# Output projection, residual, router and expert lists of a row tile, interleaved with the attention units of later row tiles

### What is the reference?

```python
h = rms_norm(x, norm_attn_g)
proj = h @ w_in
a_out = head_rms_norm(diff_attention(q, k, v, table, lam), diff_norm_g) * (1 - lam_init)
m_out = head_rms_norm(mlstm_chunkwise(mq, mk, mv, log_i, log_f), mlstm_norm_g) * o_gate
x = x + concat(a_out, m_out) @ w_out                  # output projection, residual
h2 = rms_norm(x, norm_ffn_g)
logits = h2 @ router_w + router_b                     # router, 32 experts
top_val, top_idx = top_k(logits, 4)
gates = softmax(top_val)                              # a row goes to 4 experts
x = x + sum over the row's experts e of gates[e] * expert(e, h2)
out = rms_norm(x, final_norm_g)
```

### Which lines change?

The order of the work is changed on every engine. Row tile t's output projection (now two halves of 512 columns), its residual, norm, router and list work are put between the attention units of tiles t+2 to t+4; the parts of the last tiles follow the attention. All TensorE results of that stretch other than logits and the values' product take turns in three PSUM banks (4, 5, 7). The sum of squares of the residual row moves from VectorE to ScalarE. The counting of rows uses a running sum of the earlier tiles' masks, in place of one product for each earlier tile. The residual rows are added in place, in three buffers instead of eight, and the first gather's row numbers are copied earlier in VectorE's list. The loads of the biases and of the rows for the residual are issued earlier. The core of the diff (the old functions that it replaces are in the listing above):

```diff
-        x1 = kn(pairB[:, :])
-        h2 = kn(unit10[:, 0:2048], 2)
-        h2T = [kn(unit10[:, 2048 + 1024 * i:3072 + 1024 * i]) for i in range(2)]
-        x_again = kn(unit[1][:, 0:2048], 2)
-        b_gu_rows = unit[1][0:N_EXP, 2048:4096]
+        x1 = kn(pairB[:, 0:3072], 3)
+        x1_sq = pairB[:, 3072:4096]
+        h2 = kn(pairA[:, 4096:6144], 2)
+        h2T = [kn(pairA[:, 6144 + 1024 * i:7168 + 1024 * i]) for i in range(2)]
+        b_gu_rows = pairA[0:N_EXP, 4096:6144]
         chosen = scratch[:, :].rearrange("p (t c e) -> p t c e", t=NT, c=TOP_K)
-        b_down_rows = unit[4][0:N_EXP, 0:D]
+        b_down_rows = pairA[0:N_EXP, 6144:7168]
...
+        RING = (4, 5, 7)
+        ring, ring_bank = [], {}
+        ring_read = {"weights": da_aT_ready, "ml": ml_mixed, "bias": b_ready, "mix": da_mixed, "half": x1_ready,
+                     "h2": h2T_ready, "logits": logits_read, "place": place_read}
...
+            def next_bank(what, n):
+
+                if len(ring) >= len(RING):
+                    before_it, m = ring[-len(RING)]
+                    pe.wait_ge(ring_read[before_it], m + 1)
+                ring_bank[what, n] = RING[len(ring) % len(RING)]
+                ring.append((what, n))
+                return bank(ring_bank[what, n])
...
+            def out_project(t, half):
+                if t == 0 and half == 0:
                     pe.wait_ge(w_out_in0, 16)
                     pe.wait_ge(w_out_in1, 16)
-                    pe.wait_ge(da_max, 2 * len(da_units))
+                    pe.wait_ge(ml_mixed, NT)
                 pe.wait_ge(da_mixed, t + 1)
-                if t >= 2:
-                    pe.wait_ge(x1_ready, t - 1)
-                for half in range(2):
-                    for k in range(KD):
-                        ins = pe.matmul(bank(2 * (t % 2) + half), (da_mixT, ml_mixT)[k // 4][:, k % 4, P * t:P * t + P],
-                                        w_o[k // 4][:, k % 4, HALF * half:HALF * half + HALF],
-                                        start=(k == 0), stop=(k == KD - 1))
+                ps = next_bank("half", 2 * t + half)
+                for k in range(KD):
+                    ins = pe.matmul(ps, (da_mixT, ml_mixT)[k // 4][:, k % 4, P * t:P * t + P],
+                                    w_o[k // 4][:, k % 4, HALF * half:HALF * half + HALF],
+                                    start=(k == 0), stop=(k == KD - 1))
                 ins.then_inc(out_proj_done, 1)
...
+            def place(t):
+
+                pe.wait_ge(chosen_ready, t + 1)
+                ps = next_bank("place", t)
+                ins = pe.matmul(ps[:, 0:N_EXP], before[:, :], mask[:, t % 4, :], start=True, stop=(t == 0))
                 if t:
-                    pe.wait_ge(top_ready, t)
-                for k in range(KD):
-                    ins = pe.matmul(bank(6)[:, 0:N_EXP], h2T[t % 2][:, k, :], rw[:, k, :],
-                                    start=(k == 0), stop=(k == KD - 1))
-                ins.then_inc(logits_done, 1)
-
-            def place(t):
-
-                pe.wait_ge(chosen_ready, t + 1)
-                if t:
-                    pe.wait_ge(place_read, t)
-                for s in range(t + 1):
-                    ins = pe.matmul(bank(7)[:, 0:N_EXP], (before if s == t else ones)[:, :], mask[:, s, :],
-                                    start=(s == 0), stop=(s == t))
+                    ins = pe.matmul(ps[:, 0:N_EXP], ones[:, :], mask_sum[:, t % 4, :], start=False, stop=True)
                 if t == NT - 1:
-                    for s in range(NT):
-                        ins = pe.matmul(bank(7)[:, N_EXP:2 * N_EXP], ones[:, :], mask[:, s, :],
-                                        start=(s == 0), stop=(s == NT - 1))
+                    pe.matmul(ps[:, N_EXP:2 * N_EXP], ones[:, :], mask_sum[:, t % 4, :], start=True, stop=False)
+                    ins = pe.matmul(ps[:, N_EXP:2 * N_EXP], ones[:, :], mask[:, t % 4, :], start=False, stop=True)
                 ins.then_inc(pos_ps, 1)
...
+            da_logit(0)
+            da_logit(1)
+            for u in range(2, N_UNITS + 2):
+                t = u // 4 - 2
+                da_turn_weights(u - 2)
+                if u == 2:
+                    ml_turn(NT - 1, next_bank("ml", NT - 1))
+                if u < N_UNITS:
+                    da_logit(u)
+                if u in (4, 6):
+                    turn_biases(u // 2 - 2)
+                if u % 4 == 0 and t >= 0:
+                    out_project(t, 0)
+                if u % 4 == 1 and t >= 0:
+                    out_project(t, 1)
+                    if t >= 1:
+                        turn_h2(t - 1)
+                if u % 4 == 2 and t >= 1:
+                    route(t - 1)
+                if u % 4 == 3 and t + 1 >= 0:
+                    da_turn(t + 1)
+                    if t >= 1:
+                        place(t - 1)
+                da_values(u - 2)
+            route(NT - 3)
             da_turn(NT - 1)
-            out_project(1)
-            for t in range(NT):
-                turn_h2(t)
-                if t + 2 < NT:
-                    out_project(t + 2)
-                if t == NT - 2:
-
-                    pe.wait_ge(b_gu_in, 16)
-                    pe.wait_ge(b_down_in, 16)
-                    pe.wait_ge(x1_ready, NT - 1)
-                    for f in range(2 * NF):
-                        pe.transpose(bank(0)[:, 32 * f:32 * f + 32], b_gu_rows[:, P * f:P * f + P],
-                                     ident[0:N_EXP, 0:N_EXP])
-                    for f in range(KD):
-                        ins = pe.transpose(bank(1)[:, 32 * f:32 * f + 32], b_down_rows[:, P * f:P * f + P],
-                                           ident[0:N_EXP, 0:N_EXP])
-                    ins.then_inc(b_turned, 1)
-                route(t)
-                if t:
-                    place(t - 1)
+            out_project(NT - 1, 0)
+            place(NT - 3)
+            out_project(NT - 1, 1)
+            turn_h2(NT - 2)
+            route(NT - 2)
+            turn_h2(NT - 1)
+            place(NT - 2)
+            route(NT - 1)
             place(NT - 1)
...
+            def square_x1(t):
+                act.wait_ge(x1_ready, 2 * t + 2)
+                if t:
+                    act.wait_ge(x1_squared, t)
+                act.activation(x1_sq, x1[:, t % 3, :], ACT.Square, accum_out=ssq[:, t:t + 1]).then_inc(x1_squared, 1)
...
+            def residual(t, half):
+                dve.wait_ge(out_proj_done, 2 * t + half + 1)
+                dve.wait_ge(x_again_in[t % 3], 16 * (t // 3 + 1))
+                cols = slice(HALF * half, HALF * half + HALF)
+                dve.tensor_tensor(x1[:, t % 3, cols], bank(ring_bank["half", 2 * t + half]), x1[:, t % 3, cols],
+                                  ALU.add).then_inc(x1_ready, 1)
...
+            for u in range(3, N_UNITS + 1):
+                t = u // 4 - 2
+                if u in (5, 7):
+                    take_biases(u // 2 - 2)
+                if u % 4 == 0 and t >= 0:
+                    da_mix(t)
+                    if t >= 1:
+                        scale_rows(t - 1)
+                    if t >= 2:
+                        slots(t - 2)
+                if u % 4 == 1 and t >= 0:
+                    residual(t, 0)
+                    if t >= 2:
+                        take_gates(t - 2)
+                if u % 4 == 2 and t >= -1:
+                    da_mean(t + 1)
+                    if t >= 0:
+                        residual(t, 1)
+                    if t >= 1:
+                        take_h2T(t - 1)
+                if u % 4 == 3 and t >= -1:
+                    da_norm(t + 1)
+                    if t >= 0:
+                        row_mean(t)
+                    if t >= 1:
+                        choose(t - 1)
+                da_combine(u - 1)
+                if u < N_UNITS:
+                    da_softmax_in(u)
+            residual(NT - 2, 0)
+            take_gates(NT - 4)
+            take_h2T(NT - 3)
+            residual(NT - 2, 1)
+            da_mean(NT - 1)
+            da_norm(NT - 1)
+            row_mean(NT - 2)
+            da_mix(NT - 1)
+            choose(NT - 3)
+            scale_rows(NT - 2)
+            residual(NT - 1, 0)
+            slots(NT - 3)
+            take_gates(NT - 3)
+            residual(NT - 1, 1)
+            take_h2T(NT - 2)
+            row_mean(NT - 1)
+            scale_rows(NT - 1)
+            choose(NT - 2)
+            take_h2T(NT - 1)
+            slots(NT - 2)
+            choose(NT - 1)
+            take_gates(NT - 2)
             slots(NT - 1)
...
+            dve.wait_ge(list_in, 16)
+            dve.tensor_copy(cur_x[:, :], x_idx[:, 0:2]).then_inc(cur_x_ready, 1)
             step.do(dve.tensor_tensor(eq, again(src, MAX_EXTRA), order, ALU.is_equal))
```

More of the change, by code:

```diff
@@ L191, in build @@
         gain_wide = unit[1][:, 0:1024]
+        acc = kn(pairB[:, :])
         sum_squares = kn(unit10[:, 0:2048], 2)
@@ L226, in build @@
```

(131 more changed lines are left out.)

135 lines of the change are left out of this document (57 added, 78 removed).

### What does the profiler show before the change?

One profiled execution on the slowest core, in us unless ns is written; L12 is line 12 of the kernel. 1 busy time (PEld: TensorE's weight loads), 2 busy tenths in 40 slices (PEclk: granted clock), 3 DMA queues, 4 the chain that ended last, 5 costly groups with the idle time before them and its releaser, 6 DMA issues.

```text
span 2519.1 us, 41295 instructions
## 1 busy us (share of the span) xinstructions
PE 2369.9 (94%) x15448; PEld 2020.5 (80%) x15449; DVE 779.0 (31%) x1836; ACT 600.8 (24%) x1276; POOL 247.7 (10%) x227
## 2 busy tenths in 40 slices
PE   7999999789985999989999999999999999999994
PEld 3343554465555999989999999998999999999994
DVE  2251321684454222312223223221221222222222
ACT  2112121453001222222222222221221222222223
POOL 1000000000123001100110101010100010001011
PEclk9999999899986999999999999999999999999997
DMA  7000000101224889968899979885976688788686
GB/s 276 34 0 0 1 1 34 68 1 39 86 89 160 254 274 296 294 210 269 272 283 285 293 246 291 286 268 153 289 248 214 211 255 273 234 271 279 211 256 213
DMA packets 440327, 485.94 MB, mean 193 GB/s; under 512 B 23965, under 2 KB 417357, under 8 KB 440252
## 3 DMA queue, kind: packets, MB, share of 16 engines
q1 hardware_dynamic: 419996, 450.33, 54.4%
q0 software_dynamic: 20080, 34.88, 6.6%
q10 hardware_dynamic: 208, 0.16, 0.0%
HBM read 473.41 MB, written 49.58 MB: 208 GB/s over the span
## 4 chain that ended last, share of the span: by engine, by line
PE 89%; DVE 4%; issue 3%; ACT 2%; DMA 1%; POOL 1%; SPq 0%; ACTq 0%; POOLq 0%; DVEq 0%
PE PS L896 63%; PE PS L582 14%; PE PS L768 4%; PE PS L856 2%; PE PS L838 2%; DVE unit L1357 1%; ACT unit L1068 1%; PE PS L658 0%; DVE unit L1373 0%; PE PS L661 0%; PE PS L732 0%; PE PS L790 0%; PE PS L614 0%; PE PS L707 0%; DMA out_dram<-unit 0%
## 5 line engine op out<-in xcount | busy, mean ns | idle before, releaser
L896 PE MATMUL PS<-pairA,unit 128*128 x12288 | 1585.7, 291 | 20.1 <-issue 18.1
L896 PEld LDWEIGHTS PS<-pairA,unit 128*128 128x128 f32 x12288 | 1559.6, 191 | 38.9 <-issue 28.5
L582 PE MATMUL PS<-pairA,unit 128*128 128x512 f32 (+1 forms) x544 | 246.6, 611 | 2.2 <-issue 2.2
L1561 DVE TENSOR_SCALAR unit<-PS,cur_b 128x256 f32<-128x256 f32 x256 | 112.1, 480 | 368.0 <-PE PS L896 356.8
L1135 ACT ACTIVATE unit<-PS,cur_b 128x256 f32<-128x256 f32 x256 | 107.5, 471 | 457.0 <-PE PS L896 457.0
L582 PEld LDWEIGHTS PS<-pairA,unit 128*128 128x128 f32 (+1 forms) x544 | 102.2, 191 | 139.1 <-issue 138.4
L1122 ACT ACTIVATE unit<-unit 128x512 f32<-128x512 f32 x128 | 80.8, 631 | 473.8 <-DVE unit L1561 461.7
L1126 ACT ACTIVATE unit<-PS,cur_b 128x256 f32<-128x256 f32 x256 | 107.5, 471 | 321.2 <-PE PS L896 321.2
L500 POOL DMA_INDIRECT unit<-h_dram,cur_x x66 | 68.6, 1039 | 1001.8 <-DVE cur_x L1555 987.2
L1568 DVE TENSOR_SCALAR unit<-unit 128x512 f32<-128x512 f32 x128 | 54.7, 427 | 344.7 <-ACT unit L1126 344.7
L519 POOL DMA_INDIRECT acc_dram<-pairA,cur_y x66 | 105.8, 1603 | 538.9 <-ACT pairA L1106 528.2
(11 more groups left out here) (228 smaller groups left out, 1308.8 us busy)
## 6 DMA issues: line engine op xcount, KB each, us to landing
unit<-in_expert_w_gu_dram SPq DMA_DIRECT2D x256, 1024.0 KB, 5.3
unit<-in_expert_w_down_dram SPq DMA_DIRECT2D x128, 1024.0 KB, 7.2
unit<-in_w_in_dram SPq DMA_DIRECT2D x6, 2048.0 KB, 14.7
pairB<-in_x_dram SPq DMA_DIRECT2D x8, 512.0 KB, 9.6
unit<-in_w_out_dram SPq DMA_DIRECT2D x2, 2048.0 KB, 10.4
unit<-in_x_dram SPq DMA_DIRECT2D x8, 512.0 KB, 4.6
h_dram<-unit SPq DMA_DIRECT2D x8, 512.0 KB, 2.9
acc_dram<-pairB SPq DMA_DIRECT2D x8, 512.0 KB, 5.4
```

Source lines behind the costliest of these rows:

```text
L582: ins = pe.matmul(ps, lhs, rhs, start=(k == 0), stop=(k == KD - 1))
L896: ins = pe.matmul(bank(s)[:, ITEM * j:ITEM * j + w], slot_w[s][:, k, P * j:P * j + P], xa_cols[:, ITEM * k:ITEM * k + KD * ITEM + w][:, ba ...
L1561: ins = dve.tensor_scalar(glu_t[:, c % 2, ITEM * j:ITEM * j + ITEM], bank(gate_slot)[:, ITEM * j:ITEM * j + ITEM], cur_b[:, 2 * c + j:2 * ...
```

### How long did it take before?

| what | value |
| --- | --- |
| median of 3 timed executions | 2522.94 us (2522.74 to 2524.05) |
| profiled execution: its time, and its span | 2520.8 us, 2519.1 us |
| TensorE (PE) busy over the span | 2369.9 us (94%) |
| VectorE (DVE), ScalarE (ACT), GpSimd (POOL) busy | 779.0, 600.8, 247.7 us |
| mean granted clock of TensorE | 0.969 of full |
| share of the chain that ended last: experts' products (L896) | 63% |
| the same: input projection (L582), output projection (L768) | 14%, 4% |

### What did the forecast say?

TensorE was taken as the slower engine in attention units that carry a projection. Hiding 27 of 102 us moved and shortening the end chain by 10 us gave 37 us: 2486 us, 8 times in 10 between 2470 and 2503.

### Did it help?

Run time stayed within half a per cent, down by 0.47%.

The kernel took 2510.86 us (median of 6, 2508.20 to 2513.09) against 2522.84 us of the kernel before on the same chip: a ratio of 0.9953 (95% interval 0.9940 to 0.9966), 12 us faster. The prediction of 2486 us, with a range from 2470 to 2503, missed it by 25 us.

What follows compares the result with a forecast made beforehand.

Steps and rivals of the forecast that it cites:

- 27 us of the moved work would be hidden: In attention: 17 us of idle time and 10 us from a steadier clock hide moved work; attention grows about 75 us.
- VectorE would not matter: In attention: VectorE, at 16 of 20 us, gets new work, but TensorE is slower in units that carry a projection.
- six tiles' projections move: Six of eight tiles' projections move into attention, so about 6 x 17 = 102 us leave the stretch behind it.
- the chain at the end would get about 10 us shorter: Behind attention: fewer count products, squares on ScalarE and lists already written for tiles before the last two save 10 us.
- the wait for the gather would stay: Ahead of the first turn of rows: the gather wait, part of 17.77 us of idle time, mostly stays.
- The way named for a slower end: In attention: VectorE's list delays the next unit's logits, 2 us in each of 32 units, giving 2550 us; slower 0.04.

### Why was the prediction wrong?

The main cause of the small gain: the interleaving itself hid next to nothing. About 115.2 us of TensorE work (seven projections, six routers with their turns, five counts, the biases) went in between the attention units, and the attention stretch, from the first logits to the end of the attention work, grew by 114.0 us. Of the 12 us that the kernel gained (the first product of the experts' loop comes at 776.94 us of the execution in place of 788.98), about 9.4 come from the chain behind attention and most of the rest from cheaper counts. What kept the idle time from being filled is the order of VectorE's list: it reads results out of the three shared PSUM banks behind steps that wait for other engines or take time of their own, and TensorE waits for those banks.

- **That 27 us of the moved work would be hidden in attention's idle time and by a steadier clock, so that attention would grow by 75 us for 102 us moved.** This step failed: some 1 us was hidden, and that is about the whole miss of 25 us. The estimate took idle time as room. TensorE's old wait there, for ScalarE's copies of the turned weights, did shrink from 16.6 to 1.9 us; but two new waits came, 14.5 us for the residual of a projection's second half and 7.5 us for the head mix (the scaling of a row tile's turned heads for its projection), and idle time in that stretch went from 25.2 to 29.9 us: where the estimate filled 17 us of it, 4.7 us were added. The clock gave back about 6 us (115.2 us of work moved, 109.3 us of busy time added), not 10. With nothing changed but the place of two readings in VectorE's list (residual and turned rows ahead of the head mean), the first expert product came 12.7 us earlier and the kernel took 2497.06 us; with the head mix moved as well, 17.5 us earlier in all and 2492.96 us. So some two thirds of the missing 26 us were lost to the order of that list; the rest stays open.
- **That VectorE would not matter, since TensorE is the slower one in units that carry a projection.** This failed with it, as VectorE's order counts even where VectorE has time. The 14.5 us arose in the unit behind the two that carry a row tile's projection, where VectorE stood idle for 8.59 us at one of the five waits, ahead of a mean that waits for ScalarE; the 7.5 us arose in the first of the two, ahead of the projection. When the head mix was moved ahead of the softmax, the first expert product came 4.8 us earlier for 9.2 us of waits removed, while TensorE then waited 3.1 us more at the logits, whose softmax came later, and 2.9 us at one projection. What further gain is left in these units was not tried.
- **That six tiles' projections move.** Seven do: the seventh runs beside the last two units' weights and values. Together with what the estimate left out (five counts and the biases) this changed the price of what was moved: 115.2 us for 102 us, although a tile cost 16.4 us in the chain and not 17. It changed the gain little, since almost none of it was hidden.
- **That the chain at the end would get about 10 us shorter.** Right in size: beyond the moved work the part behind attention lost about 9.4 us. With the old counting put back alone the first expert product came 7.4 us later, with the attention stretch unchanged (267.20 us): the running sum of the masks is the largest part. The other 2 us were only read from the traces. One wait of TensorE went, but shorter ones came (2.26 us ahead of the turn of the last tile's heads, 0.96 us ahead of the turn of its rows). In the timeline of the kernel before, GpSimd writes an earlier tile's four list parts (L473, the last of them shown) before it comes to the last tile's norm (L465), and the turn of that tile's rows (L778) waits 5.52 us:

```profile
743.99 0.96 POOL L473 DMA_INDIRECT list_dram<-row_id,where  x1 [0.30 <-issue]
744.97 0.58 POOL L465 TENSOR_TENSOR rstd<-ssq,neg_half 128x1 f32<-128x1 f32 x1
745.58 0.75 DVE L1424 TENSOR_SCALAR unit<-pairB,rstd 128x1024 f32<-128x1024 f32 x1 [3.80 <-POOL rstd L465]
...
746.39 1.97 PE L778 MATMUL PS<-ident,unit 128*128 128x128 f32 x8 [5.52 <-DVE unit L1424]
```

- **That the wait for the gather would stay.** It did: 17.77 us before, 17.69 us after.
- **The way named for a slower end, VectorE's list holding up TensorE.** VectorE's list did hold up TensorE, but not at the next unit's logits, where the waits were 0.7 us in all: it did so at the turn of the weights, through the shared PSUM banks. It cost 22 us in nine waits, in step with the row tiles, and not 2 us in every unit; so it ate the hidden part and the kernel did not end slower.

The Trainium skill, on its page "Perfetto Trace Analysis" under "Optimization Strategy", says of a gap that repeats on the engine that should be saturated that there may not be enough SBUF or PSUM for the next tile. This trace agrees in that the repeated gap of 2.9 us is a wait for one of three PSUM banks; but the runs took it away with the same three banks, by reading them earlier.

The same section of the Trainium skill says that stages with different busy engines may gain from being interleaved. In the kernel before TensorE is the busiest engine in both stretches (128.23 of 153.45 us and 156.21 of 186.07 us), so this case is not quite the one it speaks of. Here the interleaving hid about 1 us as it was built, and the first expert product came 17.5 us earlier once the two orders were changed.

### What carries over to other kernels?

Idle time in a stage is not by itself room for other work when the results of that work are taken up by an engine that goes through its list in order: ask, for each buffer that the two streams share, which instruction frees it and what stands ahead of that instruction. A reading that frees a shared bank belongs ahead of any step that waits for another engine; here two steps put ahead of one such step were worth as much as the whole change. And price the moved work by its own rows first, small products included: if the stage that takes it grows by nearly the same sum, most of the gain came from elsewhere, and a run that undoes the candidate (here the running sum) finds it.

### What did the hardware show unexpectedly?

A short wait sometimes cost more than its length. In the kernel after, behind the 2.89 us gap ahead of the last row tile's turn of weights (677.07 us) the logits of the next unit took 3.67 us, where the same products took 1.99 us in the run with the residual and the turned rows read ahead of the head mean, which has no such gap; over the 10 us from 674 to 684 us the granted clock was 0.83, so a part of that stretch ran at the lower of the two levels (1.2 against 2.4 GHz). TensorE had been at work without a gap for some 20 us before it. That alone does not tell when it happens: five gaps of 2.9 us stand in this kernel, and behind those that end at 560.11 and 597.78 us the logits took 1.36 and 1.57 us, as in the units without a gap, at a granted clock of 1.00 over the 10 us from 560 and from 594 us, although the second of these gaps also followed some 20 us of work. Why the clock fell behind three of the five is not shown.

The experts' loop, the same code on the same data in all these kernels, took 1726.6 to 1730.1 us in the other profiled executions and 1737.0 us in the one with the old counting, where TensorE stopped twice, for 6.43 and 4.09 us. Why it stopped is not known. A difference of a few us between kernels that differ ahead of the loop is better read at the first expert product than at the end.
